# An mLSTM gate product issued one HGRN slot later, with its PSUM bank copied to SBUF first

**Trace summary.** The page is one execution under the profiler, slowest core; times in us unless marked ns, Lnnn a source line. Parts: engine busy times, 40 slices in busy tenths (PEclk is TensorE's granted clock), DMA queues, the critical chain, the costliest instruction groups (busy, mean ns, idle before and its releaser), DMA issues.

```text
span 987.5 us, 21203 instructions; the slowest of 8 cores (968.4 to 987.5 us)
## 1 busy us (share of the span) xinstructions
PE 853.4 (86%) x6698; PEld 484.3 (49%) x6698; DVE 611.5 (62%) x1293; ACT 518.3 (52%) x1008; POOL 253.6 (26%) x388
## 2 busy tenths in 40 slices
PE   1378998889899997998997999889997998699996
PEld 1244756455556655654554455445554554344442
DVE  3275576666667767745776566754665565566654
ACT  2276748485968768446554355534553454222221
POOL 2161020304131341324233332320332333311000
PEclk9999899889999999999998999879999999899998
DMA  8987032325374364523354133622353566749643
GB/s 163 218 234 151 17 72 76 88 74 133 96 159 91 87 124 121 136 70 125 97 122 126 47 97 96 162 57 65 97 110 105 99 132 145 186 146 109 225 145 112
DMA packets 80088, 116.40 MB, mean 118 GB/s; under 512 B 6458, under 2 KB 64350, under 8 KB 77936
## 3 DMA queue, kind: packets, MB, share of 16 engines
q1 hardware_dynamic: 69600, 88.29, 31.2%
q0 software_dynamic: 9232, 26.24, 16.8%
q10 hardware_dynamic: 1152, 0.52, 0.2%
HBM read 105.46 MB, written 35.81 MB: 143 GB/s over the span
## 4 chain that ended last, share of the span: by engine, by line
PE 57%; DVE 11%; DMA 10%; issue 10%; ACT 6%; POOL 3%; SPq 1%; DVEq 0%; another core or an unknown queue 0%; ACTq 0%; POOLq 0%
DMA oCs<-arena 5%; DMA arena<-xp 4%; PE bC L544 4%; PE bA L544 3%; PE bD L2224 3%; PE bA L2224 3%; PE bD L544 3%; PE bB L2224 3%; PE bC L2224 3%; PE bB L544 3%; PE bC L1500 2%; PE bA L1500 2%; PE bD L1500 2%; PE bB L1500 2%; DVE mixT L919 2%
## 5 line engine op out<-in xcount | busy, mean ns | idle before, releaser
L1930 DVE SCALAR_TENSOR_TENSOR arena<-arena,gbc,bUT 128x514 f32<-128x514 f32 x60 | 44.8, 746 | 65.2 <-PE bUT L1593 65.0
L1942 DVE SCALAR_TENSOR_TENSOR arena<-arena,gbc,bUT 128x512 f32<-128x512 f32 x64 | 47.5, 742 | 58.4 <-PE bUT L1614 58.3
L1794 ACT ACTIVATE arena<-arena 128x256 bf16<-128x256 f32 x64 | 26.6, 416 | 75.4 <-DVE arena L1935 75.4
L490 POOL TENSOR_TENSOR arena<-arena 64x1024 bf16<-64x1024 bf16 x8 | 15.1, 1885 | 193.5 <-DVE arena L1023 193.5
L1486 POOL TENSOR_TENSOR arena<-arena 128x4 f32<-128x4 f32 (+1 forms) x20 | 18.8, 941 | 141.9 <-DVE arena L1996 141.9
L544 PE MATMUL bC<-hT,wbuf 128*128 128x512 bf16 (+1 forms) x216 | 49.7, 371 | 5.6 <-DVE mixT L1175 2.7
L995 DVE SCALAR_TENSOR_TENSOR arena<-arena,bUT 128x128 f32<-128x128 f32 x120 | 41.6, 347 | 19.1 <-PE bUT L594 8.6
L1431 POOL CAST arena<-arena 128x512 bf16<-128x512 f32 x64 | 39.7, 620 | 49.8 <-DMA arena<-sC 49.8
L1456 POOL TENSOR_TENSOR mixT<-arena 128x512 bf16<-128x512 f32 (+1 forms) x40 | 38.7, 987 | 53.2 <-DVE arena L2145 53.2
L808 ACT ACTIVATE arena<-arena 128x128 bf16<-128x128 f32 x128 | 44.6, 394 | 13.0 <-DVE arena L995 10.1
L544 PE MATMUL bA<-hT,wbuf 128*128 128x512 bf16 (+1 forms) x200 | 44.3, 359 | 6.5 <-DVE hT L218 2.5
(11 more groups left out here) (489 smaller groups left out, 2186.1 us busy)
## 6 DMA issues: line engine op xcount, KB each, us to landing
arena<-sC SPq DMA_DIRECT2D x64, 256.0 KB, 2.7
oCs<-arena SPq DMA_DIRECT2D x64, 256.0 KB, 2.9
mixT<-rsd SPq DMA_DIRECT2D x8, 1056.0 KB, 6.9
wbuf<-xp SPq DMA_DIRECT2D x16, 512.0 KB, 4.2
wbuf<-w_h POOLq DMA_DIRECT2D x12, 512.0 KB, 6.6
ohs<-arena SPq DMA_DIRECT2D x6, 1024.0 KB, 5.1
arena<-xp SPq DMA_DIRECT2D x10, 512.0 KB, 12.3
hT<-w_out POOLq DMA_DIRECT2D x8, 512.0 KB, 10.2
```

The source lines that it names most:

```text
L1930: e.scalar_tensor_tensor(out=Cst, in0=Cst, scalar=gbc[:, 4 * (j - 1) + i, hm:hm + 1], in1=U, op0=ALU.mult, op1=ALU.add)._wait_ge(s["mU_p"] ...
L1942: e.scalar_tensor_tensor(out=Cin[r % 3], in0=Cin[r % 3], scalar=gbc[:, 16 + b, hm:hm + 1], in1=bUT.rearrange("p (a b) -> p a b", a=2)[:, : ...
```

**Starting point.**

- time, median of 3 runs: 985.91 us (984.45 to 1038.06)
- the profiled execution, its own time: 989.06 us
- its span, slowest core: 987.5 us
- spans of the eight cores: 968.4 to 987.5 us
- PE busy (TensorE matmul): 853.4 us, 86%
- DVE busy (VectorE): 611.5 us, 62%
- ACT busy (ScalarE): 518.3 us, 52%
- mean granted TensorE clock, slowest core: 0.954
- chain that ended last: PE 57%, DVE 11%, DMA 10%, issue 10%

**Reference program.**

```python
b = jnp.cumsum(fc, axis=1)                      # mLSTM, one chunk
logD = b[:, :, None, :] - b[:, None, :, :] + ic[:, None, :, :]
m_inter = b + m[:, None, :]
m_t = jnp.maximum(m_inter, jnp.max(logD, axis=2))
...
num = inter[..., None] * jnp.einsum('bthk,bhkv->bthv', qc, C) + jnp.einsum('btjh,bjhv->bthv', s, vc)
h = num / jnp.maximum(jnp.abs(den), jnp.exp(-m_t))[..., None]
wC = jnp.exp(b[:, -1:] - b + ic - m_new[:, None])
dec = jnp.exp(b[:, -1] + m - m_new)
```

**Modification.** The product `g5` is issued in slot 10 instead of slot 9, and its VectorE part with it; its place in the order of the banks moves accordingly. That part now begins with a copy of the whole bank (256 columns) into an unused piece of SBUF, after which the bank is free (count 20 of `g_v` instead of 24). The operations behind it read the SBUF copy; the copy into `gbc` no longer counts.

```diff
-                    "g1": ("g_v", 0, 1), "g2": ("g_v", 0, 5), "g3": ("g_v", 0, 7), "g4": ("g_v", 0, 9), "g5": ("g_v", 0, 24)}
+                    "g1": ("g_v", 0, 1), "g2": ("g_v", 0, 5), "g3": ("g_v", 0, 7), "g4": ("g_v", 0, 9), "g5": ("g_v", 0, 20)}
...
-            h_bank_use += [(kind, 0) for kind, slot in (("g1", 3), ("g2", 5), ("g3", 6), ("g4", 7), ("g5", 9)) if slot == n]
+            h_bank_use += [(kind, 0) for kind, slot in (("g1", 3), ("g2", 5), ("g3", 6), ("g4", 7), ("g5", 10)) if slot == n]
...
-                if n == 9:
+                if n == 10:
                     dve_g5(e)
...
-            if n == 9:
+            if n == 10:
                 bank = pe_h_bank(e, "g5", 0)
                 e.wait_ge(s["g_v"], 19)
                 e.matmul(bank[:, 0:256], lhsT=ones32[0:4, :], rhs=rgdiag.rearrange("p a b c -> p (a b c)"), start=True, stop=True).then_inc(s["g_p"])
...
         def dve_g5(e):
             gv = s["g_v"]
-            bank = h_bank_of("g5", 0)
+            bank = gsc[:, 1024:1280]
             r_s = bank[0:64, 64:128].rearrange("p (b h) -> p b h", h=4)
-            e.wait_ge(s["g_p"], 5)
-            e.tensor_copy(out=gbc.rearrange("p a b -> p (a b)"), in_=bank[:, 128:256]).then_inc(gv)
+            e.tensor_copy(out=bank, in_=h_bank_of("g5", 0)[:, 0:256])._wait_ge(s["g_p"], 5).then_inc(gv)
+            e.wait_ge(gv, 20)
+            e.tensor_copy(out=gbc.rearrange("p a b -> p (a b)"), in_=bank[:, 128:256])
```

**Effect.** About level: a run takes 0.49% less time than it did.

| | before | after |
|---|---|---|
| time, median | 985.91 us | 980.49 us (979.14 to 981.44) |
| ratio, 95% interval | | 0.9951 (0.9929 to 0.9974) |
| the profiled execution, its own time | 989.06 us | 981.08 us |
| its span, slowest core | 987.5 us | 979.5 us |
| spans of the eight cores, mean | 976.8 us | 973.0 us |

What follows compares the result with a forecast made beforehand. Bound, where the change acts, by TensorE handing PSUM banks around with VectorE; 1.2 + 2.7 - 0.7 + 1.2 - 0.3 = 4.1 us saved, nearly all reaching the end: 982.0 us, range 978.5 to 985.3.

Steps and rivals of the forecast that it cites:

- The sum: Tenth HGRN slot and the work behind it: 1.2 + 2.7 - 0.7 + 1.2 - 0.3 = 4.1 us saved, nearly all reaching the end.
- The product's own 0.7 us: Spreading product at line 1108: its 0.67 us of matmul only moves to another slot, saving nothing.
- The gain of the clock: Gate projection in the tenth HGRN slot: clock holds with the gap mostly gone, worth up to 1.7 us, counted as 1.2.
- the wait for the query bank: Same slot: the second gate projection now reuses the query bank and waits some 0.7 us, an estimate.
- the cost of the copy: VectorE: 128x256 copy takes about 0.4 us; with the chain behind it, delays TensorE by some 0.3 us.
- the wait for the product's input: Before the spreading product, line 1108: TensorE's 1.23 us wait for VectorE goes, its input being ready a whole slot.
- The bank wait: Gate projection at line 544, bank bC: the 2.74 us wait goes, as VectorE no longer holds the bank over it.
- the earlier start of the state updates: VectorE, tenth HGRN slot: state updates, which began at 172.23 us, can begin about 1.4 us earlier.
- The strongest way to the other side: Longer VectorE chain (about 1.5 us) ahead of scan and state rounds: TensorE waits each round at low clock; 987.5 us.

**Why the prediction was right, with terms that were off.**

The main cause of the faster kernel is the later slot, not the copy. In slot 9, counted from 0 and measured from the first score matmul of slot 8 to its own, TensorE used to stand 1.23 us for the product's input and 2.74 us for a bank that VectorE still held (2.1 to 2.7 us on the eight cores), and then ran a gate projection at half clock. With the product moved alone, its bank held to the last operation, slot 9 took 6.89 us against 12.24 us before, the same as with the whole change (6.88), and slots 9 to 39 took 254.03 us against 257.92 before and 254.05 with the whole change. With the copy alone slot 9 took 11.75 us. These are means of the eight cores, of one execution each.

**The sum.** The forecast was 4.1 us saved and 982.0 us, in a range of 978.5 to 985.3; measured were 980.49 us and, on the mean of the cores, 3.8 us saved. The slowest core of the kernel before, and behind the dots that of the changed one:

```profile
169.38 0.38 PE L658 MATMUL bS<-arena,mixT 128*128 128x128 bf16 x4 [0.25 <-DVE arena L1004]
171.59 0.40 PE L594 MATMUL bUT<-arena 128*128 128x128 bf16 x4
175.53 0.28 DVE L1004 SCALAR_TENSOR_TENSOR arena<-bD,P,arena 128x64 bf16<-128x64 f32 x1
181.72 0.22 PE L658 MATMUL bS<-arena,mixT 128*64 128x64 bf16 x1
...
166.88 0.38 PE L658 MATMUL bS<-arena,mixT 128*128 128x128 bf16 x4 [0.26 <-DVE arena L1004]
170.82 0.27 DVE L1004 SCALAR_TENSOR_TENSOR arena<-bC,P,arena 128x64 bf16<-128x64 f32 x1
```

From the scores of slot 8 (line 658) to the key-value product (line 594) it is 2.21 us before and 1.03 after; from there to the gate projection 4.02 and 1.17; from there to the scores of slot 9 6.11 and 4.64. That is 5.50 us less in the slot. The product's own 0.7 us comes back in slot 10.

That the forecast saving and the 3.8 us of the mean lie so close is in part luck. The gain of the clock was booked 0.5 us too small, the wait for the query bank 0.4 us and the cost of the copy 0.1 us too large; against that, the wait for the product's input was booked 0.6 us too large, and 0.8 us lost in slot 12 were not booked at all. The median time of the slowest core fell by more, 5.4 us, but it scatters more than the change is worth: the eight cores of the changed kernel took 966.2 to 979.5 us in one execution.

**The wait for the product's input was to go, 1.2 us.** Too large. Only 0.6 us of it was real: the key-value product behind it needs the key copy of VectorE, which ends later than TensorE gets there now, and stands 0.65 us for it (0.74 on three cores). A wait that goes uncovers the next one. With the input made early and the product left in slot 9, the wait fell from 1.22 to 0.29 us, and slot 9 by 0.7 us on the mean.

**The bank wait was to go, 2.7 us, with 0.7 us given back for the query bank.** Right in kind, the second part too large: the projection that reuses the query bank waits 0.26 us. VectorE gets to the query (line 1004) 3.94 us after the scores of slot 8, against 6.15 before: 2.2 us earlier, of which 1.2 us is the earlier start of the state updates (1.66 against 2.85 us after the scores; 1.4 us was said) and the rest the seven operations that no longer stand between.

**The clock was to give 1.2 us.** It gave more, 1.7 us by the kernel in which the long wait was filled with matmuls (below), but the step named the wrong order. The prediction read the half clock as what follows the idle stretch. The windows of the kernel before show that it began ahead of it (length, then busy time of TensorE, its weight loads, VectorE, ScalarE and GpSimd, then the granted clock):

```profile
169.39:171.39 2.00, 0.77 (x6) 0.49 (x6) 1.45 (x4) 1.19 (x2) 0.00 (x0) 1.00 0.14 38
171.39:172.89 1.50, 1.48 (x23) 1.04 (x21) 0.56 (x2) 0.28 (x1) 0.00 (x0) 0.93 0.79 203
172.89:175.39 2.50, 0.00 (x0) 0.00 (x0) 2.26 (x10) 1.85 (x6) 0.00 (x0) 0.50 0.69 274
175.39:178.39 3.00, 2.78 (x7) 1.02 (x8) 0.75 (x6) 1.05 (x1) 2.05 (x2) 0.50 0.10 30
178.39:181.39 3.00, 3.00 (x15) 1.33 (x14) 0.00 (x0) 0.91 (x2) 0.92 (x2) 0.81 0.64 81
```

TensorE had been busy 0.77 us in the first two microseconds, then almost without a pause for 1.3 us; then the clock fell, on this core 0.2 us before the long wait began, on the others up to 2.1 us before it. What the long wait did was to keep it low: with that wait filled by six unused matmuls, the clock fell in the same place but was back after 3.4 us instead of 6.8, and slot 9 took 10.55 us against 12.24. The Trainium skill, page "TensorE: Matmul & The Clock Gate", section "A second HAM failure mode: psum-queue depth-cycling", tells of a kernel in which short waits in a cycle of PSUM banks drag the clock down and up again. By that reading the trace agrees: 0.50 around the bank wait before, 1.00 through the whole slot after. The changed kernel, which stands 0.65 us there, kept the full clock in slot 9 on all eight cores of its first profiled execution, and so did the kernel with the move alone.

**What the sum did not have.** Slot 12 took 0.8 us more on the mean, 12.43 us against 11.64. Nothing of the change lies there. TensorE waits at the end of slot 11 in both kernels, and the clock is then at half for 3.4 us on some cores and for 6.8 on others:

```profile
144.67 1.28 DVE L919 SCALAR_TENSOR_TENSOR mixT<-arena 128x1088 bf16<-128x1088 f32 x1
...
188.13 4.21 POOL L482 TENSOR_TENSOR mixT<-mixT 128x2112 bf16<-128x2112 bf16 x1
...
188.41 5.08 DVE L919 SCALAR_TENSOR_TENSOR mixT<-arena 128x1088 bf16<-128x1088 f32 x1
...
194.52 0.38 PE L622 MATMUL bD<-identb,mixT 128*128 128x128 bf16 x4 [1.61 <-ACT arena L756]
```

These are rows of the changed kernel's slowest core, the first with GpSimd idle. In the others the VectorE operation runs beside a GpSimd one, a ScalarE operation follows it, and TensorE waits for that; the kernel before has the same rows, with 4.21, 5.09 and 1.61 us. Two of eight cores had the long form before, six with the change, two with the product moved alone, one with the copy alone, all eight with the input made early, none with the long wait filled; the changed kernel run a second time had it on three of the six cores that had the full clock otherwise. In all these executions the low stretch was the long one exactly where it began 0.2 to 0.8 us after the first score matmul of slot 11 (22 cores), and the short one where it began earlier or later (31 cores; one core of the move alone had none). So the length goes with the moment at which the clock falls, and what sets that moment stays open. Here it ate 0.8 us of the 4.6 us that slots 9 and 10 had saved.

**The copy and the longer VectorE chain were to cost 0.3 us.** They cost 0.16 us: slot 10, which has the state rounds, takes 10.72 us with the copy and 10.56 without. The strongest way to the other side, that this chain makes TensorE stand in each state round and lose the clock, did not come: the clock is 1.00 there, and slot 10 grew by 0.79 us, 0.63 us with the product (0.69 us of matmul) and 0.16 us with the copy.

**The slowest core hides changes of this size.** With the product moved alone the mean span fell by 2.7 us while the slowest core's ratio was 0.9992 (0.9953 to 1.0031). The cores differ in the mLSTM part, where TensorE waits for state casts of GpSimd. Its waits on core 3 and on core 4 of the changed kernel, from the end of the HGRN slots on (engine, tile, line, what it waited for: us, times, longest):

```profile
PE bS L1612 <- POOL arena L1432: 15.2, 11, 2.7
...
PE bS L1612 <- POOL arena L1432: 8.1, 7, 1.7
```

That is 7 us between two cores with the same work, nearly twice what the change is worth.

**What to carry to other kernels.**

A side product in a fixed rotation of PSUM banks costs the next user of its bank all that stands ahead of its readers on the other engine. Put it where its input is an old result and the bank's next use is far off; then there is no need to copy the bank out first, and a copy alone, behind the same queue, frees it hardly sooner. Price a wait on TensorE with the clock it keeps low behind it (here 1.7 us on top of a wait of up to 2.7), and look what is hidden under a wait before booking all of it. For effects under 1%, compare the same slot on all cores, not only the slowest core's time.

**What the runs showed of the hardware that was not expected.**

- The half clock came ahead of the long wait: TensorE was busy 0.77 us of 2 us, then 1.3 us nearly without a pause, and the granted clock fell to 0.50 while it was working. With the product's input made early it fell on four cores only 0.3 to 0.8 us after work had begun again, behind 2.8 to 3.0 us of standing at 1.00. The low stretches of these slots were 3.4 or 6.8 us long, and once 10.2.
- A VectorE operation that began behind a GpSimd one took four times as long: line 919 (128x1088) took 5.08 us beside a GpSimd product of 4.21 us, and 1.28 us where GpSimd was idle. It ended 1.15 us after the GpSimd product did. For the next head on the same core it began 0.5 us ahead of the GpSimd product and took 1.72 us, and the GpSimd product took 5.26 us. The Trainium skill, "GPSIMD Engine Reference", section "1. Specifications", says that the two share SBUF interfaces and contend when the VectorE instruction has two SBUF inputs, as this one has; the trace agrees. It stands ahead of the ScalarE operation that TensorE waits for at the end of slot 11.
- The clock is not always one of 0.50 and 1.00. In the second run of the changed kernel, cores 2 and 3 were granted 0.81 from 157 to 316 us without a break, here on core 2 with TensorE busy:

```profile
173.00:175.00 2.00, 2.00 (x9) 0.82 (x8) 1.12 (x4) 1.50 (x3) 0.68 (x1) 0.81 0.53 169
175.00:177.00 2.00, 2.00 (x14) 1.05 (x12) 0.00 (x0) 1.83 (x3) 2.00 (x3) 0.81 0.71 296
```

  Slot 10 took 12.36 us there. The Trainium skill, "TensorE: Matmul & The Clock Gate", section "Seeing it yourself", tells of such a third level, 81.2%, and states it for the whole die; these rows agree in the level and differ in its reach, as cores 0 and 1 of the same die stood at 1.00 from 173 to 177 us. The measurement decides.
